# Hybrid attention layer on eight cores: where the softmax sums, the gates and the query rotation run, and how a block ends

**Profile.** How to read it: one execution, slowest core, us unless ns; L and a number is a source line. 1 busy time by engine, 2 the same in 40 slices (tenths; PEclk the granted TensorE clock), 3 DMA queues, 4 the chain that set the end, 5 groups by cost and what they waited for, 6 DMA issues and landing times.

```text
span 748.5 us, 10803 instructions; the slowest of 8 cores (693.4 to 748.5 us)
## 1 busy us (share of the span) xinstructions
PE 668.6 (89%) x3514; PEld 317.1 (42%) x3514; DVE 400.3 (53%) x587; ACT 345.1 (46%) x547; POOL 115.2 (15%) x123
## 2 busy tenths in 40 slices
PE   2797989999999999999998888897977999999990
PEld 1243445655554333455444334443433444444440
DVE  2357444422245766544384668878898733433431
ACT  2246241200048878855364667785865322222211
POOL 3405000400100021200420033212254000000000
PEclk9999999999999999999999999999989999999996
DMA  8999998780010013870000010345685573211211
GB/s 175 225 243 246 207 222 161 139 131 1 7 32 1 2 29 57 159 201 18 22 2 0 4 36 1 71 93 113 142 197 197 194 254 117 113 57 57 113 58 64
DMA packets 18074, 77.78 MB, mean 104 GB/s; under 512 B 2888, under 2 KB 3656, under 8 KB 14416
## 3 DMA queue, kind: packets, MB, share of 16 engines
q0 software_dynamic: 8096, 40.67, 28.3%
q1 hardware_dynamic: 9904, 36.23, 14.5%
HBM read 94.21 MB, written 11.53 MB: 141 GB/s over the span
## 4 chain that ended last, share of the span: by engine, by line
PE 69%; DMA 7%; DVE 6%; issue 5%; another core or an unknown queue 4%; ACT 4%; POOL 2%; POOLq 1%; SPq 1%; DVEq 0%; ACTq 0%
PE psd L655 69%; DMA w_r<-wti 4%; DMA xs_r<-xu 3%; DVE p_r L623 1%; DVE acc_r L623 1%; ACT pmb_r L620 1%; ACT ze_r L620 1%; DVE oc_r L623 1%; DVE z_r L623 1%; POOL p_r L623 1%; POOLq L1770 1%; SPq L200 1%; ACT rim_r L620 0%; DVE gA_r L623 0%
## 5 line engine op out<-in xcount | busy, mean ns | idle before, releaser
L655 PE MATMUL psd<-x_r,w_r 128*128 128x512 bf16 (+1 forms) x1344 | 273.4, 361 | 8.8 <-DVE z_r L623 4.6
L655 PEld LDWEIGHTS psd<-x_r,w_r 128*128 128x128 bf16 x1344 | 129.7, 98 | 143.9 <-issue 16.1
L655 PE MATMUL psd<-wo_r,gA_r 128*128 128x512 bf16 x352 | 83.1, 379 | 0.0
L620 ACT ACTIVATE pmb_r<-psd 128x768 bf16<-128x768 f32 (+2 forms) x80 | 67.7, 878 | 20.7 <-PE psd L655 12.3
L620 ACT ACTIVATE junk_r<-xo_r 128x512 f32<-128x512 f32 x44 | 27.7, 629 | 104.4 <-DVE xo_r L623 96.9
L655 PE MATMUL psd<-x_r,wkv_r 128*128 128x512 bf16 (+1 forms) x192 | 43.0, 383 | 24.4 <-DMA wkv_r<-wkv 17.9
L623 DVE TENSOR_TENSOR xo_r<-psd,xo_r 128x512 f32<-128x512 f32 x44 | 30.2, 689 | 63.8 <-PE psd L655 63.8
L620 ACT ACTIVATE ze_r<-ze_r 128x512 f32<-128x512 f32 (+1 forms) x96 | 55.6, 589 | 4.3
L655 PEld LDWEIGHTS psd<-wo_r,gA_r 128*128 128x128 bf16 x352 | 34.4, 98 | 41.1
L620 ACT ACTIVATE ze_r<-z_r 128x512 f32<-128x512 f32 (+1 forms) x48 | 28.2, 589 | 49.4 <-DVE z_r L623 29.5
L655 PE MATMUL psd<-Qn_r,K_r 128*128 128x384 bf16 (+3 forms) x184 | 44.4, 335 | 5.1 <-DVE oc_r L636 3.3
(11 more groups left out here) (138 smaller groups left out, 849.0 us busy)
## 6 DMA issues: line engine op xcount, KB each, us to landing
w_r<-wti POOLq DMA_DIRECT2D x28, 512.0 KB, 15.4
xo_r<-xo SPq DMA_DIRECT2D x11, 1024.0 KB, 7.2
out<-xo_r SPq DMA_DIRECT2D x20, 512.0 KB, 2.7
xs_r<-xu POOLq DMA_DIRECT2D x8, 1024.0 KB, 21.6
wo_r<-wo POOLq DMA_DIRECT2D x4, 2048.0 KB, 14.6
w_r<-wmk POOLq DMA_DIRECT2D x8, 512.0 KB, 45.5
xs_r<-xu SPq DMA_DIRECT2D x4, 768.0 KB, 18.4
wkv_r<-wkv POOLq DMA_DIRECT2D x4, 512.0 KB, 13.5
```

Of the source, the lines that this page charges most:

```text
L620: self.P.op("act", lambda e: e.activation(out=out, in_=in_, func=func, **kw), reads, writes, 0.19 + n / 1200.0)
L655: ins = e.matmul(out, lhsT=l, rhs=r, start=s0, stop=s1, skip_group_check=True)
```

**Old kernel.**

| | before |
|---|---|
| time, median of 3 (lowest to highest) | 752.74 us (752.62 to 754.2) |
| the profiled execution: its time, span of its slowest core | 750.04 us, 748.5 us |
| spans of cores 0 to 3 | 748.5, 712.0, 693.4, 718.1 us |
| spans of cores 4 to 7 | 746.8, 711.1, 694.8, 726.6 us |
| busy on core 0: TensorE, VectorE, ScalarE, GpSimd | 668.6, 400.3, 345.1, 115.2 us |
| granted TensorE clock, core 0 | 0.976 |
| chain of work that ended last: TensorE, DMA, VectorE, ScalarE, GpSimd | 69%, 7%, 6%, 4%, 2% |

**Task.**

```python
def mla_attention(c_q, c_kv, k_pe_in, g_q, g_kv, w_uq, w_ukv, cos, sin):
    q = (rms_norm(c_q, g_q) @ w_uq).reshape(B, S, 8, 128 + 64)
    q_nope, q_pe = q[..., :128], apply_rope(q[..., 128:], cos, sin)
    kv = (rms_norm(c_kv, g_kv) @ w_ukv).reshape(B, S, 8, 128 + 128)
    k_nope, v = kv[..., :128], kv[..., 128:]
    k_pe = apply_rope(k_pe_in, cos, sin)              # shared by all heads
    s = (q_nope . k_nope + q_pe . k_pe) * 192 ** -0.5  # for each head
    s = where(k_chunk <= q_chunk, s, -1e30)            # chunks of 64 frames
    return softmax(s) @ v                              # (B, S, 1024)

def hybrid_layer(x, mem, ...):
    h = rms_norm(x, g_in)
    (c_q, c_kv, k_pe, z_mla, q_swa, k_swa, v_swa, z_swa, q_mem, z_mem) = split_cols(h @ w_in, IN_SIZES)
    y_mla = mla_attention(...) * silu(z_mla)
    y_swa = swa_attention(...) * silu(z_swa)           # window of 128 frames, sinks, T5 bias
    y_mem = memory_attention(...) * silu(z_mem)        # 256 memory tokens
    return x + concatenate([y_mla, y_swa, y_mem]) @ w_out

# x (2, 4096, 2048) float32, one layer, then rms_norm(h, norm_final)
```

**Patch.** The pair sums, the products of the gates and, in roles 0 to 2, the rotation of the queries have VectorE as their only engine; role 3 keeps the rotation's choice open between VectorE and GpSimd. The scheduler starts no VectorE operation that reads or writes no PSUM inside one of the last four GpSimd operations. `sums` holds partial sums back and adds the first two straight into the running sum, and the last into its bf16 form, where it used to copy. `close` is now queued when the sums of a unit are listed; it multiplies the reciprocal by the gate (`rim`), and `back` multiplies its PSUM pair by that in one product. The copy `oc` is gone. The limits and rates in `TUNE` are others.

```diff
--- before.py
+++ after.py
@@ -54,8 +54,9 @@
 
 
 
-TUNE = [(64, 200, 60, 1.7, .12, .25, 202), (24, 100, 40, 1.7, .25, .35, 202),
-        (48, 200, 60, 1.4, .2, .35, 196), (32, 200, 80, 1.4, .2, .2, 200)]
+
+TUNE = [(64, 200, 40, 2.0, .2, .25, 196, False), (24, 140, 60, 1.7, .35, .5, 202, False),
+        (32, 200, 40, 2.5, .12, .16, 196, False), (48, 200, 60, 1.4, .2, .35, 196, True)]
 
 
 class Stub:
@@ -250,6 +251,7 @@
         bankers = [o for o in self.all if o.banks]
         bankp = 0
         qfree = {"sp": 8.0, "pool": 8.0}
+        pool = []
         live = 0
         gone = []
         popped = 0.0
@@ -323,6 +325,10 @@
                     elif o.i > mark + look:
                         continue
                     s = max(free[e], o.est[e])
+                    if e == "dve" and not o.banks:
+                        for a, b in pool:
+                            if a <= s < b:
+                                s = b
                     fin = s + o.eng[e][1]
                     if len(o.eng) > 1 and any(max(free[x], o.est[x]) + o.eng[x][1] < fin - 0.01 for x in o.eng):
                         continue
@@ -381,6 +387,8 @@
                 b.left -= 1
             free[e] = fin
             o.start = s
+            if e == "pool" and o.mb is None:
+                pool = pool[-3:] + [(s, fin)]
             if o.mb is not None:
                 t = max(fin + 1.2, qfree[e])
                 both = max(0.0, qfree["pool" if e == "sp" else "sp"] - t)
@@ -1054,10 +1062,10 @@
         t, ps = self.gate_of(kind, c)
         us = slice(self.O0[u], self.O0[u] + T)
         if kind == "zA":
-            self.tt(ALU.mult, t[:, us], z[:, :], ze[:, :], [zp, zep], [ps[u]], T, False, True)
+            self.tt(ALU.mult, t[:, us], z[:, :], ze[:, :], [zp, zep], [ps[u]], T)
         else:
-            self.tt(ALU.mult, z[:, :], z[:, :], ze[:, :], [zp, zep], [zp], T, False, True)
-            self.tt(ALU.mult, t[:, us], z[:, :], t[:, us], [zp, ps[u]], [ps[u]], T, False, True)
+            self.tt(ALU.mult, z[:, :], z[:, :], ze[:, :], [zp, zep], [zp], T)
+            self.tt(ALU.mult, t[:, us], z[:, :], t[:, us], [zp, ps[u]], [ps[u]], T)
 
 
     def over(self, o, l, T, dst, gp, split):
@@ -1211,9 +1219,9 @@
             for g in range(4):
                 i0 = 32 * (g ^ 1)
                 P.dma("sp", v[32 * g:32 * g + 32, :], a[i0:i0 + 32, :], reads=[ap], writes=[vp], mb=.06, what="swap")
-            self.tt(ALU.mult, a[:, :], a[:, :], cs[:, 0, us], [ap, csp], [ap], T, False, "only")
-            self.tt(ALU.mult, v[:, :], v[:, :], cs[:, 1, us], [vp, csp], [vp], T, False, "only")
-            self.tt(ALU.add, self.Q[p][2][:, us], a[:, :], v[:, :], [ap, vp], [self.Q[p][3][u]], T, False, "only")
+            self.tt(ALU.mult, a[:, :], a[:, :], cs[:, 0, us], [ap, csp], [ap], T, False, TUNE[self.role][7])
+            self.tt(ALU.mult, v[:, :], v[:, :], cs[:, 1, us], [vp, csp], [vp], T, False, TUNE[self.role][7])
+            self.tt(ALU.add, self.Q[p][2][:, us], a[:, :], v[:, :], [ap, vp], [self.Q[p][3][u]], T, False, TUNE[self.role][7])
             return c
 
         def kg(u):
@@ -1368,64 +1376,108 @@
 
     def sums(self, st):
 
+
         P = self.P
         key = (st["p"], st["b"])
         W = self.T[st["b"]]
         pb, pbp = st["pb"]
         lv = self.tree.setdefault(key, [[], []])
-        acc = self.acc.get(key)
-        if acc is None:
-            acc = self.acc[key] = P.new("acc", [128, 2, 512], F32) + ([False],)
-        a, ap, used = acc
+        if key not in self.acc:
+            self.acc[key] = P.new("acc", [128, 2, 512], F32) + ([False], [])
+        a, ap, used, held = self.acc[key]
         cols = st["cols"]
 
-        def into(src, sp, lo, w, c0):
-            if not used[0]:
-                used[0] = True
-                assert lo == 0 and c0 == 0
-                self.cp(a[:, :, 0:w], src[:, :, 0:w], [sp], [ap], 2 * w)
-            else:
-                self.tt(ALU.add, a[:, :, c0:c0 + w], a[:, :, c0:c0 + w], src[:, :, lo:lo + w], [sp, ap], [ap], 2 * w)
+        def first(x, xp, y, yp, w):
+            self.tt(ALU.add, a[:, :, 0:w], x[:, :, 0:w], y[:, :, 0:w], [xp, yp], [ap], 2 * w)
+            used[0] = True
+
+        def add(x, xp, lo, w, c0):
+            self.tt(ALU.add, a[:, :, c0:c0 + w], a[:, :, c0:c0 + w], x[:, :, lo:lo + w], [xp, ap], [ap], 2 * w)
+
+        def whole(x, xp):
+            if used[0] and held:
+                add(*held.pop(0), 0, cols, 0)
+            elif len(held) == 2:
+                first(*held.pop(0), *held.pop(0), cols)
+            held.append((x, xp))
+
+        def piece(x, xp, lo, w, c0):
+            if used[0]:
+                return add(x, xp, lo, w, c0)
+            used[0] = True
+            h, hp = held.pop(0)
+            self.tt(ALU.add, a[:, :, c0:c0 + w], h[:, :, c0:c0 + w], x[:, :, lo:lo + w], [hp, xp], [ap], 2 * w)
+            for l, r in ((0, c0), (c0 + w, W)):
+                if r > l:
+                    self.cp(a[:, :, l:r], h[:, :, l:r], [hp], [ap], 2 * (r - l))
+
+        def rest():
+            for l in (1, 0):
+                for x, xp in lv[l]:
+                    whole(x, xp)
+                lv[l] = []
+
+        def fold(cols):
+
+            if cols > W:
+                while held:
+                    h, hp = held.pop(0)
+                    if used[0]:
+                        add(h, hp, 0, cols, 0)
+                    elif held:
+                        first(h, hp, *held.pop(0), cols)
+                    else:
+                        self.cp(a[:, :, 0:cols], h[:, :, 0:cols], [hp], [ap], 2 * cols)
+                        used[0] = True
+                if self.wcols[key] > W:
+                    self.tt(ALU.add, a[:, :, 0:W], a[:, :, 0:W], a[:, :, W:2 * W], [ap], [ap], 2 * W)
+                    self.wcols[key] = W
 
         if st["whole"]:
+            self.wcols[key] = cols
             lv[0].append((pb, pbp))
             if len(lv[0]) == 2:
                 (x, xp), (y, yp) = lv[0]
                 lv[0] = []
                 t, tp = P.new("p2", [128, 2, cols], BF16)
-                self.tt(ALU.add, t[:, :, :], x[:, :, 0:cols], y[:, :, 0:cols], [xp, yp], [tp], 2 * cols, True, True)
+                self.tt(ALU.add, t[:, :, :], x[:, :, 0:cols], y[:, :, 0:cols], [xp, yp], [tp], 2 * cols, True)
                 lv[1].append((t, tp))
             if len(lv[1]) == 2:
                 (x, xp), (y, yp) = lv[1]
                 lv[1] = []
                 self.tt(ALU.add, x[:, :, :], x[:, :, :], y[:, :, :], [xp, yp], [xp], 2 * cols, True)
-                into(x, xp, 0, cols, 0)
-            st["wc"] = cols
-            self.wcols[key] = cols
+                whole(x, xp)
         else:
-            self.rest_of(key, lv, into)
-            per = self.fold_acc(key, a, ap, W, used)
+            w_ = self.wcols.get(key, W)
+            if w_ > W or not (used[0] or held):
+                cols = w_
+                rest()
+                fold(w_)
             for u, tile, o, c0, w, _ in st["ps"]:
-                into(pb, pbp, o, w, c0)
+                if not used[0] and not held:
+                    assert c0 == 0 and w == W
+                    self.cp(a[:, :, 0:w], pb[:, :, o:o + w], [pbp], [ap], 2 * w)
+                    used[0] = True
+                else:
+                    piece(pb, pbp, o, w, c0)
         if st["last"]:
-            self.rest_of(key, lv, into)
-            self.fold_acc(key, a, ap, W, used)
+            cols = self.wcols.get(key, W)
+            rest()
+            fold(cols)
             h, hp = P.new("accb", [128, 2, W], BF16)
-            self.cp(h[:, :, :], a[:, :, 0:W], [ap], [hp], 2 * W)
+            if held:
+                x, xp = held.pop(0)
+                if used[0]:
+                    self.tt(ALU.add, h[:, :, :], a[:, :, 0:W], x[:, :, 0:W], [ap, xp], [hp], 2 * W)
+                elif held:
+                    y, yp = held.pop(0)
+                    self.tt(ALU.add, h[:, :, :], x[:, :, 0:W], y[:, :, 0:W], [xp, yp], [hp], 2 * W)
+                else:
+                    self.cp(h[:, :, :], x[:, :, 0:W], [xp], [hp], 2 * W)
+            else:
+                self.cp(h[:, :, :], a[:, :, 0:W], [ap], [hp], 2 * W)
             self.accb[key] = (h, hp)
-
-    def rest_of(self, key, lv, into):
-        cols = self.wcols.get(key)
-        for l in (1, 0):
-            for x, xp in lv[l]:
-                into(x, xp, 0, cols, 0)
-            lv[l] = []
-
-    def fold_acc(self, key, a, ap, W, used):
-        cols = self.wcols.get(key, W)
-        if cols > W and used[0]:
-            self.tt(ALU.add, a[:, :, 0:W], a[:, :, 0:W], a[:, :, W:2 * W], [ap], [ap], 2 * W)
-            self.wcols[key] = W
+            self.soon(1, lambda: self.close(*key))
 
     def back(self, st):
         P = self.P
@@ -1444,11 +1496,13 @@
         self.mm(lst, rd, [self.PS[ob], self.PS[ob + 1]], "back")
         if st["last"]:
             W = self.T[bq]
-            o, op = P.new("oc", [128, 2, W], F32)
```

(18 more changed lines are left out.)

**Predicted.** TensorE, busy for 89% of the slowest core's span, was the bound, so only its losses could come back: 9 us of waits and about 2 us at the sweep's end, 752.7 - 11 = 741.7 us; predicted 741.5, between 733.5 and 749.5.

**Outcome.** Change in run time: -1.6%.

The changed kernel takes 741.56 us (median of 4, 740.46 to 744.06); the kernel before took 753.47 us beside it (median of 4). The ratio is 0.984, with a 95% interval of 0.981 to 0.988: 11.9 us faster. The profiled execution of after took 744.06 us, with a span of 742.3 us on core 0, again the slowest core. Some executions of these kernels are disturbed, with the cores of a die at a lower granted clock, and about 100 us longer at worst; times and ratios here are of the undisturbed ones.

The account below looks back on a forecast made before the run.

Parts of the forecast that it names:

- The main mechanism: In the MLA sweep, GpSimd's rotary products stretch VectorE's sums, with ScalarE and TensorE waiting behind; without GpSimd arithmetic this goes.
- the 11 us that were to come back in the sweep: MLA sweep: 9 us from three TensorE waits and about 2 us from fewer gaps at the sweep's end.
- Three waits of TensorE in the sweep: MLA sweep: waits of 4.6, 3.3 and 3.2 us for query copy, output copy and rotated query; 9 of 11.1 back.
- The 5.97 us of one bf16 sum: MLA sweep: a VectorE pair sum took 5.97 us beside GpSimd's rotary products; a larger one 0.69 us with GpSimd resting.
- VectorE takes on 17 us of rotations: MLA sweep: 27 products and sums of about 0.65 us, mostly hidden, as about as much stretching and copying leaves VectorE.
- 2 us from the clock at the end of the sweep: Sweep's end: granted clock 0.90 with 26.07 us of matmuls; fewer gaps should give back about 2 us.
- The projections stay, to within a few us: Projections and output stage keep their matmuls; new stream rates and look-ahead limits may move either by a few us.
- The way to the other side: At 12 block ends, a PSUM pair held longer costs TensorE 1.2 us each, about 14 us: 756 us; chance of slower 0.09.

Follow-up runs that it names:

- Spare products: The changed kernel plus 27 GpSimd products into a tile nobody reads: 764.2 us planned anew; issued with the order kept, 758.4 us, or 753.4 us when nothing waits for them.

**Why the prediction was right.**

The main cause of the gain: while GpSimd computes on tiles in SBUF, VectorE's instructions with two inputs there get longer, and in this kernel's sweep ScalarE's exponentials, and TensorE behind them, wait for VectorE. Moving the pair sums, gate products and query rotations from GpSimd to VectorE, with nothing else changed and the order kept, took the kernel from 753.2 to 737.4 us. Putting 27 products that nobody reads or waits for onto GpSimd beside the changed kernel made VectorE busy 14.5 us longer in the sweep with the same 191 instructions and TensorE's waits for exponentials 14.2 us instead of 8.1, and took the kernel from 741.6 to 753.4 us, back to where it began.

The prediction was 741.5 us, and 741.56 us was measured. The main mechanism was right; that the number fits to 0.1 us is luck. Of the 11 us that were to come back in the sweep, 10.2 did in the two profiled executions; the output projection, for which nothing was forecast, gave 1.5 us and the projections cost 5.5 us, which leaves 6.2 us; the medians lie 11.9 us apart, and the other 5.7 were in no sum. Point by point:

- *Three waits of TensorE in the sweep, 11.1 us in all, give 9 us back: 4.6 us behind a pair sum that GpSimd's work stretches, 3.3 us for the copy of a block's output, 3.2 us for a query that GpSimd rotates.* The size was right: the three waits are gone, the listed waits of the sweep fell from 23.6 to 14.2 us, by 9.4, and the sweep by 10.2 us. What each wait stood for was right in part. With only the operations moved to VectorE and the order kept, the first wait went; the one for the output's copy fell from 3.3 to 0.9 us although the copies were still there, so most of it wasn't the copy's price; and the wait for the rotated query stayed, 3.6 us for VectorE against 3.2 for GpSimd, so at that place of the order GpSimd wasn't what made it late.
- *The 5.97 us of one bf16 sum is stretching by GpSimd's products beside it.* Right that such sums are stretched: the eight of that shape went from 12.0 to 4.5 us. With the 27 idle products beside the changed kernel they took 5.6 us, and the sixteen of the same shape that read the exponentials 12.9 us against 8.7. No single instruction came back to 5.97 us; with the idle products the longest took 2.06 us, 0.84 more than its usual 1.22.
- *VectorE takes on 17 us of rotations, and about as much leaves it.* The rotations cost 17 us (nine of each of three operations, 12.3 us for the long and 4.8 us for the short ones). More left than came: VectorE's busy time in the sweep fell by 17.6 us. With the operations moved in place it fell by only 5.4 us, and the time was no longer for it.
- *2 us from the clock at the end of the sweep.* Hardly there: in the 31 us around the sweep's end the granted clock was 0.94 against 0.90, and the matmuls were busy 0.7 us less with four fewer on record. The sweep as a whole went from 0.94 to 0.98, and its matmuls from 126.8 to 125.1 us busy, with 5 fewer on record. With the idle products the sweep was 151.1 us long again at 0.98, so the clock is not what made it short.
- *The projections stay, to within a few us.* They took 5.5 us more in the profiled pair. One wait for a query of the memory group went from 1.2 to 7.6 us, and the 31 us around it (91 to 122 us) ran at a granted clock of 0.89 against 1.00. In the three kernels with the old limits and rates that wait was 0.8 to 2.1 us, in the other kernels 6.3 to 7.6 us; but with the old limits and rates in the changed kernel the stage still took 428.6 us, so what made it longer stays open. This term had been put at zero.
- *The way to the other side: a block's PSUM pair stays taken until sum, reciprocal and gate product are through, 1.2 us at each of 12 ends.* It was not taken: no wait of TensorE in the sweep was put down to VectorE's product that frees this pair. What grew, from 0.3 to 3.4 us in five waits, are the waits for ScalarE's logarithm and exponential of the sum (`rim`), the first of which reads the PSUM pair of the sum. Waits for the product that frees the block's pair do show where the order was another or VectorE was slower: 3.0 us with the old limits and rates, 2.6 us with the idle products, not 14.

The profiled executions are 6.0 us apart (750.04 and 744.06 us), the medians 11.9: the profiled one of before was 3.4 us faster than its median, that of after 2.5 us slower. The windows account for the 6. For the rest there is only an estimate: over its other executions core 0 of the kernel before had a mean clock of 0.962 to 0.977, that of the changed kernel 0.980 to 0.984, while the profiled ones had 0.976 and 0.977; one per cent of 668 us of matmuls is 6.7 us. That the gaps in the sweep set the clock wasn't tested.

What stays open is the other two parts. With the block ends of before put back the changed kernel took 743.6 us, with the limits and rates of before 749.0 us; the engines alone, in the old order, took 737.4 us, and its interval (0.976 to 0.987) overlaps that of the whole change (0.981 to 0.988). So nothing measured shows that block ends and tuning add to the engines' gain. The tuning is worth 7 us only beside the new block ends and the new plan that comes with them. Open, too, is how much of the loss before was stretching and how much was waiting for GpSimd's own results (ScalarE waited 4.2 us there for two of its pair sums, the second just behind the end of the sweep): the idle products show that stretching alone can make a loss of that size, not that the other part was nothing.

**What to carry to other kernels.**

An engine that looks idle isn't free. Before giving work to GpSimd, look at what VectorE does at that moment, and compare the mean length of one VectorE instruction, grouped by shape, with the shortest of its kind. Where a scheduler plans the whole kernel anew for every edit, stages that the edit never touches move by as much as the effect sought; compare stage by stage, and make the deciding experiment with the plan held fixed and only the engine of an operation, or a load that nobody waits for, changed.

**What the runs showed of the hardware.**

VectorE's delay beside GpSimd isn't limited to one GpSimd instruction. In the kernel before, a bf16 sum that takes 0.56 us alone ran from 503.18 to 509.15 us, across five GpSimd products that followed one another from 503.12 to 508.73 us. The first four of the five in the timeline of the kernel before (start, length, engine, operation):

```profile
503.12 1.28 POOL L623 TENSOR_TENSOR qu_r<-qu_r,csq_r 128x512 f32<-128x512 f32 x1
504.34 1.27 POOL L623 TENSOR_TENSOR qv_r<-qv_r,csq_r 128x512 f32<-128x512 f32 x1
505.57 0.98 POOL L623 TENSOR_TENSOR qu_r<-qu_r,csq_r 128x384 f32<-128x384 f32 x1
506.53 1.25 POOL L623 TENSOR_TENSOR Qp_r<-qu_r,qv_r 128x512 bf16<-128x512 f32 x1
```

The Trainium skill, page "SBUF — State Buffer", section "Who interferes with whom", says that a VectorE instruction with two SBUF inputs contends with a GpSimd instruction that reads SBUF, and that the one that issues first holds the shared ports for its whole length while the other is blocked. The trace agrees with the first half. Read as a wait for one instruction, the second half would have let the sum in at 504.40 us, at the end of the first product; the measured 5.97 us decides: the sum ended at 509.15 us, behind the fifth. In the kernel with 27 idle products no VectorE instruction of the sweep took more than 2.06 us, so runs of GpSimd work don't always cost that much.

The same section says that a VectorE instruction with at most one SBUF input, outside certain modes, doesn't contend. The trace agrees: the product with an operand in PSUM took 1.22 us with GpSimd at work during all of it, as it does alone. One SBUF input didn't always keep an instruction clear, though: a cast of VectorE from bf16 to float32, which reads one SBUF tile, took 1.40 us in the kernel before while a GpSimd product ran, and 0.69 us later in the same sweep with GpSimd at rest. First GpSimd, then VectorE:

```profile
440.72 1.72 POOL L623 TENSOR_TENSOR qu_r<-qu_r,csq_r 128x512 f32<-128x512 f32 x1
```

```profile
441.58 1.40 DVE L636 CAST acc_r<-p_r 128x1024 f32<-128x1024 bf16 x1
...
480.38 0.69 DVE L636 CAST acc_r<-p_r 128x1024 f32<-128x1024 bf16 x1
```

The projection stage, with 2046 to 2054 weight loads, took between 419.6 and 443.2 us over nine kernels of six plans, while the three kernels that share the plan of after lay between 427.8 and 429.8 us. Spare products, which add nothing to that stage, moved it by 9.9 us when the host planned anew and by 1.2 us at most when it did not.
